# Two transformer blocks on one core: the weight sums of a seven-product matrix multiplication formed by accumulating DRAM-to-DRAM transfers instead of on VectorE

### What is the reference?

```python
xn = modulate(rms_norm_2(h, norm_ffn_g), shift, scale)      # 512 x 1024
ffn = (jax.nn.silu(xn @ w_gate) * (xn @ w_up)) @ w_down     # w_gate, w_up: 1024 x 2816
```

### What does the change do?

A DRAM tensor `sums` of four planes is added, each with 128 x 18 x 512 values (4.72 MB). GpSimd, after its first small operation and once a matmul of the forget gate is done, copies weight planes into the four planes and then adds onto them with four accumulating transfers, three steps of which wait for one another: sum 0 is a21 + a22, sum 3 is a21 + a11, sum 1 is sum 0 + a11, sum 2 is sum 1 + a12. Some of these have the opposite sign of the operands before, and the signs are put right in the activations' sums (a scale of -1 in `high_t` and `low_t`) and in the last product. The host lays the four pieces of blocks 4 to 21 out as four planes. In the seven-product stage the operands now come in four parts with a buffer of their own each (3584 of `wraw`'s 4096 columns), seven pieces of 256 KB per hidden block where before there were four, in rows of 2 KB instead of 8 KB; a part's load waits for the split of the same part of the block before. `sum_w` and its buffer are gone.

```diff
+PART_AT = (CH, CH + 1024, 0, 512)
+PART_SEM = (("d_ro0", 528, 16), ("d_ro1", 528, 16), ("d_ro2", 528, 16), ("d_vec", 16, 32))
+FAST_W = NFAST * 512
...
+def part_loaded(f, part):
+    name, base, step = PART_SEM[part]
+    return name, base + step * (f + 1)
...
+        wrf = wraw[:, :, :].rearrange("p a n -> p (a n)")
+        sums = nc.dram_tensor("weight_sums", (4 * P * FAST_W,), F, kind="Internal").ap()
...
-        wsum = sb(b3, [P, 3, T2])
...
+        def fast_w(z, n):
+            at = 128 * W_AT["gu2", FAST][0] + z * P * FAST_W
+            return W[at:at + n * P * FAST_W].rearrange("(z f p n) -> p z f n", z=n, f=NFAST, p=P)
+        def long_rows(x, z):
+            at = z * P * FAST_W
+            return x[at:at + P * FAST_W].rearrange("(a n) -> a n", n=CH)
...
+            def part(f, z):
+                done = (split_count(FAST0 - 2 + z // 2) if f == 0 else split_count(FAST0 + f - 2) + z + 1)
+                sp_.wait_ge(S["w_hi"], done)
+                sp_.wait_ge(S["w_lo"], done)
+                if f == 0 and z == 1:
+                    sp_.wait_ge(S["d_sum"], 128)
+                at, sem = PART_AT[z], S[PART_SEM[z][0]]
+                two = wrf[:, at:at + 1024].rearrange("p (b n) -> p b n", b=2)
+                if z == 0:
+                    sp_.dma_start(two, fast_w(0, 2)[:, :, f, :]).then_inc(sem, 16)
+                elif z == 1:
+                    sp_.dma_start(two, fast_s(0, 2)[:, :, f, :]).then_inc(sem, 16)
+                elif z == 2:
+                    sp_.dma_start(wrf[:, at:at + 512], fast_s(2, 1)[:, 0, f, :]).then_inc(sem, 16)
+                else:
+                    sp_.dma_start(wrf[:, at:at + 512], fast_w(2, 1)[:, 0, f, :]).then_inc(sem, 16)
+                    sp_.dma_start(wrf[:, at + 512:at + 1024], fast_s(3, 1)[:, 0, f, :]).then_inc(sem, 16)
...
             rstd(0, 5)
+            fast = W[128 * W_AT["gu2", FAST][0]:128 * W_AT["gu2", FAST][0] + 4 * P * FAST_W]
+            po.wait_ge(S["mm_f"], 1)
+            for dst, src in ((0, 3), (3, 3), (1, 0), (2, 1)):
+                po.dma_start(long_rows(sums, dst), long_rows(fast, src), max_dma_last_dim=8192).then_inc(S["d_sum"], 16)
+            po.wait_ge(S["d_sum"], 64)
+            po.dma_start(long_rows(sums, 0), long_rows(fast, 2), accum_op=ALU.add, max_dma_last_dim=8192).then_inc(S["d_sum"], 16)
+            po.dma_start(long_rows(sums, 3), long_rows(fast, 0), accum_op=ALU.add, max_dma_last_dim=8192).then_inc(S["d_sum"], 16)
+            po.wait_ge(S["d_sum"], 96)
+            po.dma_start(long_rows(sums, 1), long_rows(sums, 0), accum_op=ALU.add, max_dma_last_dim=8192).then_inc(S["d_sum"], 16)
+            po.wait_ge(S["d_sum"], 112)
+            po.dma_start(long_rows(sums, 2), long_rows(sums, 1), accum_op=ALU.add, max_dma_last_dim=8192).then_inc(S["d_sum"], 16)
             rstd(2, 5)
...
-                ac.activation(ths[i][:, :, :], tfs[i], ACT.Copy).then_inc(S["xh"], 1)
+                ac.activation(ths[i][:, :, :], tfs[i], ACT.Copy, scale=(1.0 if i == 2 else -1.0)).then_inc(S["xh"], 1)
...
-                if part == 0:
-                    ac.wait_ge(S[f"d_w{n % 2}"], 16 * (n // 2 + 1))
-                else:
-                    ac.wait_ge(S["gu_x"], 4 * f + (2, 3, 4)[part - 1])
+                ac.wait_ge(S[part_loaded(f, part)[0]], part_loaded(f, part)[1])
...
-            def sum_w(f, i):
-                n = FAST0 + f
-                a11, a12, a22, a21 = (wraw[:, n % 2, 512 * z:512 * z + 512] for z in range(4))
...
-                dv.tensor_tensor(out, x, y, op).then_inc(S["gu_x"], 1)
...
-                dv.tensor_tensor(aG[:, FAST + f, :], gs[f % 2], gc, ALU.mult).then_inc(S["gu_a"], 1)
+                dv.scalar_tensor_tensor(out=aG[:, FAST + f, :], in0=gs[f % 2], scalar=-1.0, in1=gc, op0=ALU.mult,
+                                        op1=ALU.mult).then_inc(S["gu_a"], 1)
```

More of the change, by code:

```diff
@@ L121, with w_loads @@
 FAST_PART = (0, 0, 1, 1, 2, 3, 3)
+PART_AT = (CH, CH + 1024, 0, 512)
+PART_SEM = (("d_ro0", 528, 16), ("d_ro1", 528, 16), ("d_ro2", 528, 16), ("d_vec", 16, 32))
+FAST_W = NFAST * 512
+def w_loads(n):
+    return (n if n < FAST0 + NFAST else n - NFAST) // 2 + 1
+def part_loaded(f, part):
+    name, base, step = PART_SEM[part]
+    return name, base + step * (f + 1)
 def fast_done(f, b):
@@ L239 @@
     "tl_d", "tl_h", "tl_y", "tl_sq", "tl_q", "tl_pow", "tl_tr", "y_hi", "y_lo",
-    "mm_w2b", "ev_w2b", "mm_gu", "gu_s", "gu_a", "gu_x", "gu_p", "gu_c", "out_s",
+    "mm_w2b", "ev_w2b", "mm_gu", "gu_s", "gu_a", "gu_p", "gu_c", "out_s",
 )
 DMA_SEMS = tuple(f"d_h{k}" for k in range(8)) + ("d_con", "d_vec", "d_w0", "d_w1", "d_ro0", "d_ro1", "d_ro2", "d_rope",
-                                                 "d_out")
+                                                 "d_sum", "d_out")
 FIRST_W = ("d_w0", "d_ro0", "d_ro1", "d_ro2")
@@ L465, in X, with fast_s @@
             return h[:, k, 16:T1]
+        def fast_w(z, n):
+            at = 128 * W_AT["gu2", FAST][0] + z * P * FAST_W
+            return W[at:at + n * P * FAST_W].rearrange("(z f p n) -> p z f n", z=n, f=NFAST, p=P)
+        def fast_s(z, n):
+            at = z * P * FAST_W
+            return sums[at:at + n * P * FAST_W].rearrange("(z f p n) -> p z f n", z=n, f=NFAST, p=P)
+        def long_rows(x, z):
+            at = z * P * FAST_W
+            return x[at:at + P * FAST_W].rearrange("(a n) -> a n", n=CH)
         def part_of(x, n, z):
@@ L494, in weights @@
                 if n >= 2:
-                    sp_.wait_ge(S["w_hi"], split_count(n - 2))
-                    sp_.wait_ge(S["w_lo"], split_count(n - 2))
+                    done = split_count(n - 2)
+                    if n in (FAST0 + NFAST, FAST0 + NFAST + 1):
+                        done = split_count(FAST0 + NFAST - 2) + (2, 4)[n - FAST0 - NFAST]
+                    sp_.wait_ge(S["w_hi"], done)
+                    sp_.wait_ge(S["w_lo"], done)
                 if n >= 2 and ORDER[n - 2] in RAW_USED:
@@ L539, in _ @@
                     ada(a)
-            for n in range(AT["down", 21] + 3, len(ORDER)):
+            for n in range(AT["down", 21] + 3, FAST0):
+                weights(n)
+            for f in range(NFAST):
+                for z in range(4):
+                    part(f, z)
+            for n in range(FAST0 + NFAST, len(ORDER)):
                 weights(n)
@@ L714, in v_ends @@
                 for n in (AT[name, 0], AT[name, 1]):
-                    pe.wait_ge(S[f"d_w{n % 2}"], 16 * (n // 2 + 1))
+                    pe.wait_ge(S[f"d_w{n % 2}"], 16 * w_loads(n))
                 for k in range(8):
@@ L1575, in split @@
                     ac.wait_ge(S[USED[ORDER[n - 2]][0]], USED[ORDER[n - 2]][1])
-                ac.wait_ge(S[f"d_w{n % 2}"], 16 * (n // 2 + 1))
+                ac.wait_ge(S[f"d_w{n % 2}"], 16 * w_loads(n))
                 o = W_OFF.get(n, 0)
@@ L2204, in high_t @@
                 ac.wait_ge(S["xs"], XS0[3] + 8 + i + 1)
-                ac.activation(ths[i][:, :, :], tfs[i], ACT.Copy).then_inc(S["xh"], 1)
+                ac.activation(ths[i][:, :, :], tfs[i], ACT.Copy, scale=(1.0 if i == 2 else -1.0)).then_inc(S["xh"], 1)
             def high(f, part):
                 bs = [b for b in range(7) if FAST_PART[b] == part]
-                n = FAST0 + f
-                raw_ = wraw[:, n % 2, :]
-                src = (raw_[:, 0:1024], wsum[:, 0:2, :].rearrange("p a n -> p (a n)"), wsum[:, 2, :], raw_[:, 1024:CH])[part]
+                src = wrf[:, PART_AT[part]:PART_AT[part] + 512 * len(bs)]
                 last = 7 * f + bs[-1]
-                if part == 0:
-                    ac.wait_ge(S[f"d_w{n % 2}"], 16 * (n // 2 + 1))
-                else:
-                    ac.wait_ge(S["gu_x"], 4 * f + (2, 3, 4)[part - 1])
+                ac.wait_ge(S[part_loaded(f, part)[0]], part_loaded(f, part)[1])
                 ac.wait_ge(S["mm_gu"], fast_done(0, last - 8) if last >= 8 else 2 * FAST - 2 if last < 4 else 2 * FAST)
@@ L3051, in low_t @@
                 dv.wait_ge(S["xh"], 57 + i)
-                dv.tensor_tensor(tls[i][:, :, :], tfs[i], ths[i][:, :, :].bitcast(F), ALU.subtract).then_inc(S["xl"], 1)
-            def sum_w(f, i):
-                n = FAST0 + f
-                a11, a12, a22, a21 = (wraw[:, n % 2, 512 * z:512 * z + 512] for z in range(4))
[L3058 to L3065, removed]
-                dv.tensor_tensor(out, x, y, op).then_inc(S["gu_x"], 1)
+                dv.scalar_tensor_tensor(out=tls[i][:, :, :], in0=tfs[i], scalar=(1.0 if i == 2 else -1.0),
+                                        in1=ths[i][:, :, :].bitcast(F), op0=ALU.mult, op1=ALU.subtract).then_inc(S["xl"], 1)
             def low(f, part):
                 bs = [b for b in range(7) if FAST_PART[b] == part]
-                raw_ = wraw[:, (FAST0 + f) % 2, :]
-                src = (raw_[:, 0:1024], wsum[:, 0:2, :].rearrange("p a n -> p (a n)"), wsum[:, 2, :], raw_[:, 1024:CH])[part]
+                src = wrf[:, PART_AT[part]:PART_AT[part] + 512 * len(bs)]
```

(12 more changed lines are left out.)

### What does the profiler show before the change?

The page is one execution under the profiler, slowest core; times in us unless marked ns, Lnnn a source line. Parts: engine busy times, 40 slices in busy tenths (PEclk is TensorE's granted clock), DMA queues, the critical chain, the costliest instruction groups (busy, mean ns, idle before and its releaser), DMA issues.

```text
span 1536.3 us, 27973 instructions
## 1 busy us (share of the span) xinstructions
PE 1483.9 (97%) x11804; PEld 1312.1 (85%) x11804; DVE 1025.0 (67%) x1446; ACT 655.3 (43%) x1052; POOL 23.3 (2%) x20
## 2 busy tenths in 40 slices
PE   7999999999998999999999899999989999999998
PEld 7998878889997999999778667768667999998876
DVE  5543447875536977777665776676778888885454
ACT  4433443342334212212343555546646555554343
POOL 0000000000000000000000020000000000000000
PEclk9999999999999999999999999999999999999999
DMA  5131024443232233232344212110112233322222
GB/s 182 57 111 56 15 70 159 149 141 117 97 110 77 103 110 131 103 107 100 131 165 154 73 54 106 55 36 28 42 42 111 83 110 110 111 94 79 91 95 83
DMA packets 37708, 147.76 MB, mean 96 GB/s; under 512 B 4304, under 2 KB 4432, under 8 KB 27856
## 3 DMA queue, kind: packets, MB, share of 16 engines
q1 hardware_dynamic: 36288, 142.76, 26.9%
q10 hardware_dynamic: 1152, 2.16, 0.4%
q0 software_dynamic: 144, 1.05, 0.2%
HBM read 143.86 MB, written 2.10 MB: 95 GB/s over the span
## 4 chain that ended last, share of the span: by engine, by line
PE 82%; DVE 9%; ACT 5%; issue 2%; DMA 1%; POOL 0%; ACTq 0%; DVEq 0%; SPq 0%
PE ps L586 19%; PE ps L588 18%; PE ps L587 18%; PE ps L1527 4%; PE ps L1525 4%; PE ps L1526 4%; ACT t L1578 2%; DVE t L2303 2%; PE ps L622 1%; PE ps L623 1%; PE ps L624 1%; PE ps L1231 1%; DMA t<-in_XT 1%; PE ps L1200 1%; PE ps L790 1%
## 5 line engine op out<-in xcount | busy, mean ns | idle before, releaser
L586 PE MATMUL ps<-t 128*128 128x258 f32 (+4 forms) x2160 | 688.5, 319 | 23.9 <-DVE t L2351 9.1
L588 PE MATMUL ps<-t 128*128 128x258 f32 (+4 forms) x2160 | 677.0, 313 | 0.0
L587 PE MATMUL ps<-t 128*128 128x258 f32 (+4 forms) x2160 | 675.4, 313 | 0.0
L586 PEld LDWEIGHTS ps<-t 128*128 128x128 f32 (+1 forms) x2160 | 406.8, 188 | 68.5 <-issue 16.7
L588 PEld LDWEIGHTS ps<-t 128*128 128x128 f32 (+1 forms) x2160 | 406.6, 188 | 26.9
L587 PEld LDWEIGHTS ps<-t 128*128 128x128 f32 (+1 forms) x2160 | 407.5, 189 | 24.1
L2303 DVE TENSOR_TENSOR t<-t 128x1024 fp32r<-128x1024 f32 (+2 forms) x121 | 205.6, 1699 | 211.5 <-ACT t L1578 211.5
L1578 ACT ACTIVATE t<-t 128x1024 fp32r<-128x1024 f32 (+2 forms) x121 | 174.0, 1438 | 196.2 <-PE ps L588 173.2
L1527 PE MATMUL ps<-t 128*128 128x256 f32 x504 | 142.6, 283 | 0.0
L1525 PE MATMUL ps<-t 128*128 128x256 f32 x504 | 142.5, 283 | 0.1
L1526 PE MATMUL ps<-t 128*128 128x256 f32 x504 | 141.3, 280 | 0.0
(11 more groups left out here) (326 smaller groups left out, 1740.8 us busy)
## 6 DMA issues: line engine op xcount, KB each, us to landing
t<-in_W SPq DMA_DIRECT2D x75, 1024.0 KB, 4.8
t<-in_W SPq DMA_DIRECT2D x62, 512.0 KB, 3.3
t<-in_W SPq DMA_DIRECT2D x100, 256.0 KB, 3.7
t<-in_W SPq DMA_DIRECT2D x4, 644.0 KB, 3.8
t<-in_XT ACTq DMA_DIRECT2D x8, 264.0 KB, 8.9
out<-t SPq DMA_DIRECT2D x8, 256.0 KB, 2.7
t<-in_ROPE POOLq DMA_DIRECT2D x1, 1024.0 KB, 5.3
t<-in_CONS SPq DMA_DIRECT2D x1, 423.0 KB, 12.2
```

Source lines behind the costliest of these rows:

```text
L586: pe.matmul(out, wh, xh, start=first, stop=False)
L587: pe.matmul(out, wh, xl, start=False, stop=False)
L588: return pe.matmul(out, wl, xh, start=False, stop=last)
```

### What were the times without the change?

| | |
|---|---|
| time, median of 3 runs (lowest to highest) | 1536.72 us (1536.3 to 1538.63) |
| the profiled execution's own time, its span | 1538.07 us, 1536.3 us |
| PE busy over the span | 1483.9 us (97%) |
| DVE, ACT, POOL busy | 1025.0 (67%), 655.3 (43%), 23.3 us (2%) |
| chain that ended last: PE, DVE, ACT, DMA | 82%, 9%, 5%, 1% |
| granted TensorE clock | 0.995 |
| DMA: bytes, mean rate | 147.76 MB, 96 GB/s |
| q0 (the queue that GpSimd issues on): bytes | 1.05 MB |
| the one transfer that GpSimd issues (ROPE, 1024 KB) | 5.3 us from issue to landing |
| first and last matmul of the seven-product stage (line 1525) | 1217.7 and 1399.2 us |
| ACT's weight split (line 1578) waiting for a weight load, 30 to 400 us | 16.8 us in 5 waits, the longest 6.6 |

### What did the forecast say?

The prediction took TensorE as the limit where the change removes work: 1536.7 us plus 0 for the sums, 0 for the new loads and 1 for early waits, about 1538 us, between 1533 and 1550 us.

### What happened to the run time?

Run time went up by 1.2%.

The changed kernel took 1556.0 us (median of 4 runs, 1555.68 to 1556.53) against 1537.49 us for the kernel before in the same session (median of 4, 1536.3 to 1538.63): ratio 1.0121, 95% interval 1.0108 to 1.0134. It is 1.2% slower, 18.5 us. The profiled execution has a span of 1553.9 us against 1536.3 us, so 17.6 us are to be found in the traces.

The account below looks back on a forecast made before the run.

Parts of the forecast that it names:

- The gain: Seven-product stage: taking 72 sum operations, about 50 us of busy time, off VectorE lies wholly under PE; worth about 0.
- The new loads of that stage: Seven-product stage: load, high and low part take about 6 of a block's 10.08 us; PE stays full, cost 0.
- The time of the transfers: Eight GpSimd transfers, 37.7 MB: 190 to 290 us, ending near 250 to 350 us, before GpSimd's operation at 490.63 us.
- the early cost of the transfers: Beside the early transfers: one or two ScalarE waits for weight loads grow a microsecond each; 0 to 4 us, taken as 1.
- The rival of the prediction: Through the second attention: accumulating transfers hold DMA engines, weight and modulation loads land several microseconds late; about 1548 us; slower 0.37.

### Why was the prediction wrong?

**The main cause.** The change adds eight transfers of 4.72 MB that keep the DMA engines full from 66.6 to 244.2 us. A 1 MB weight load that TensorE needs soon takes 11.6 and 12.6 us beside them instead of 4.8 and 4.7, a modulation load of 256 KB takes 9.4 instead of 2.9, and at these three places there is little or no slack, so TensorE waits. That is the whole loss, as far as the runs can tell. With the transfers alone added to the kernel before, it took 1554.81 us (ratio 1.0114); with the transfers alone taken out of the changed kernel, 1538.12 us (1.0004); with the same transfers started at 492.7 us, beside the first feed-forward, 1538.42 us (1.0010); the whole change took 1556.0 us (1.0121).

**The gain was put at 0, and it was 0.** The prediction said that the sums leave VectorE, but that TensorE sets the pace of the seven-product stage. VectorE's total fell by 42.4 us, a stretch of 70 us there kept 586 matmuls and 70.00 us of PE, and the stage took 181.3 us before and 181.4 after.

**The new loads of that stage were put at 0, and they cost 0.** The loop of load, high and low part was estimated at 6 of 10 us, at 182 GB/s and a DMA share of about 0.5. The loads took 2.6 to 4.9 us at 182 to 196 GB/s and a share of 0.57 to 0.67, and PE was idle 0.1 us. The version without transfers, with all of the new loads and without the sums on VectorE, is at 1.0004 (0.9995 to 1.0014).

**The time of the transfers came out just under what was expected, and so near only by luck.** 190 to 290 us were expected, from the one GpSimd transfer of the kernel before (198 GB/s) and with adding at half the rate; it was 178. Neither rate was met: four copies took 67.6 us together (279 GB/s), an adding transfer alone 29.7 and 26.6 us (159 and 178 GB/s), two at once 50 us (about 188). The fast copies made up for the slow adds. GpSimd's next operation was never in danger.

**The step that failed: the early cost of the transfers, put at 0 to 4 us and taken as 1; it was 18.5 us.** The prediction read two stretches. At 120 to 160 us it saw idle DMA engines (a share of 0.08) and took the loads of the first attention to have slack; from 230 us it took ScalarE to be waiting for weight loads, and let one or two of those waits grow by a microsecond each. Three things in it were wrong.

First, the place. Between 120 and 160 us nothing was lost: PE was busy 40.00 of 40 us before and after. The loads that cost time were issued at 79.7 and 193.6 us, on either side of that stretch, and a low share does not show them: it says how little is moved, not how urgently. The raw buffers of the two value projections are released only by their last matmul, so the next load starts then and TensorE needs it soon after. Both waits stood in the trace of the kernel before: ACT waited 6.6 us at 85.2 and 3.4 us at 194.0 us for exactly these two loads, the second of them 4.73 us on the chain of waits. They are 10.0 of the 16.8 us that ACT waited for weight loads between 30 and 400 us, in 5 waits; the other three lie after 300 us, and between 200 and 300 us, where the prediction placed such waits, ScalarE waited for no weight load.

Second, the size. The growth of one wait was put at a microsecond, with nothing behind it. Beside full DMA engines the first load grew by 6.8 us and TensorE's wait there to 3.4 us; the second load grew by 7.9 us and TensorE's wait to 8.7 us; the 256 KB load in the second attention grew by 6.5 us, and TensorE waited 2.7 us. After the first two the kernel was 13.6 us late, after the third 17.2.

Third, **the clock was not in the sum at all.** With these waits the granted clock fell to 0.50 for 3.2, 10.1 and 6.6 us, where it had been 1.00. Over the stretch that holds them PE was idle 12.5 us longer and, with the same 2286 matmuls, busy 5.3 us longer. So a wait costs about two fifths more than it lasts here. Over the whole span it is 11.5 us of idle time and 6.1 us of busy time.

**The rival of the prediction was right in kind, small in size and wrong in place.** It said that long runs of the transfers let loads land several microseconds late through the second attention, for 1548 us. The delay is that, but three quarters of it arose before the second attention, and the price was 8 us more. It also blamed the adding transfers; with the four plain copies alone the kernel already took 1543.27 us.

### What carries over to other kernels?

Work that was moved from an engine off the path onto the DMA queues won nothing here, and it was not free: the other loads got slower for as long as it lasted, the two 1 MB loads that mattered by 2.4 and 2.7 times. Before placing a large background transfer, look in the trace for loads that are issued late and needed at once (a buffer freed by the last matmul of a stage, an in-order queue with a waiting load ahead), not for a low DMA share, and place it beside a stage where the splitting engine waits for TensorE and not for loads: there the same transfers cost about 1 us. In an engine's fixed order of instructions, ask also what stands behind the operation that waits for a late load. Add to every new TensorE wait what the clock takes with it.

### What did the hardware show that was not expected?

- The delay of a weight load hardly depended on how many transfers were outstanding: 11.6 us with four copies (issued at 79.7 us), 12.5 us with the last two of them (119.5 us), 11.5 us with two adding transfers (137.4 us), 12.6 us with one (193.6 us), all with the DMA engines full. The Trainium skill, page "DMA: Bandwidth & Descriptors", section "Queues, rings and completion order", says that each DMA engine takes turns between the queues that have work, a packet at a time. The trace agrees in that four transfers on one queue are no worse than one; that a load takes 2.4 to 2.7 times its time and not twice is not explained by any run here, and no run separates a wait for the DMA engines from one for the memory.
- In stretches without another load, copies from DRAM to DRAM moved 328 GB/s with the DMA engines at a share of 0.99, adding transfers 217 GB/s at 1.04. So by bytes an add occupied the engines 1.5 to 1.6 times as long as a copy (columns of the stretches as before):

```profile
69.00:79.00 10.00, 9.95 (x122) 9.75 (x124) 5.60 (x6) 4.45 (x7) 0.35 (x1) 1.00 0.99 328
...
222.00:234.00 12.00, 10.21 (x92) 7.64 (x96) 3.88 (x7) 3.58 (x10) 0.00 (x0) 1.00 1.04 217
```

- Small loads suffered at least as much. Three of 256 KB, issued within 0.9 us of one another beside the last adding transfer, landed after 9.1 to 9.6 us, against 2.6 to 3.6 before. The median of 15.8 us beside the first feed-forward is of loads that are issued 0.4 us behind a 1 MB load on the same queue; there they took 5.1 us before.
